# Feed-forward down products as seven block products in two passes over the weights

### What does this kernel compute?

```python
D_MODEL, SEQ, D_FF, CONV_W, DEPTH_2 = 1024, 512, 2816, 3, 2

def conv_ffn(h, w_up, conv_w, conv_b, w_down):
    up = h @ w_up                                   # 512 x 1024 by 1024 x 5632
    up = lax.conv_general_dilated(
        up, conv_w[:, None, :], window_strides=(1,), padding=[(CONV_W - 1, 0)],
        dimension_numbers=('NWC', 'WIO', 'NWC'), feature_group_count=2 * D_FF) + conv_b
    val, gate = jnp.split(up, 2, axis=-1)
    return (jax.nn.silu(gate) * val) @ w_down       # 512 x 2816 by 2816 x 1024

# second_block, for i in range(DEPTH_2):
        x = x + g_m * y                             # y: attention (i = 0), S5 mixer (i = 1)
        h = rms_norm(x, norm_ffn[i]) * (1.0 + sc_f) + sh_f
        x = x + g_f * conv_ffn(h, ffn_w_up[i], ffn_conv_w[i], ffn_conv_b[i], ffn_w_down[i])
```

### What does the change do?

The 4 x 2 tiles of the output become two passes. Pass p takes tokens 128p to 128p+127 and 256+128p to 256+128p+127 as the two block rows, the halves of the 1024 columns as the two block columns, and pairs of inner tiles as the inner two blocks. For each of 11 such pairs, seven products (of the Strassen-Winograd form) are added up in seven PSUM banks instead of eight products. VectorE makes four sums of the activations (128x128) and four of the weights (128x512) for each pair, in two sets of buffers. After the first pass ScalarE copies the seven banks to SBUF and VectorE joins them into four output quadrants during the second pass; after the second pass it joins from the banks. The weights are loaded once for each pass. Of the diff, the buffers, the order of loads, the products, the copies, the sums and the joins:

```diff
+FF_M = FF_T // 2
...
-        out += [[rows(I["ffn_w_down_2"][i], 4 * j, min(4, FF_T - 4 * j), 0, D)] for j in range(6)]
+        out += [[rows(I["ffn_w_down_2"][i], 4 * j, min(4, FF_T - 4 * j), 0, D)] for _ in range(2) for j in range(6)]
...
-    first_tiles = (1, 2, 3, 0) if side else (2, 3, 0, 1)
-    last_unit = {b // 2: i for i in range(FF_T) for b in [2 * (i % depth)]}
+    n_down = 2 * len(kts)
+
+    bank_of = dict(zip(range(1, 8), (2, 3, 4, 5, 6, 7, 0) if side else (4, 5, 6, 7, 0, 1, 2)))
+    last_unit = {b: i for i in range(FF_T) for b in (2 * (i % depth), 2 * (i % depth) + 1)}
+    ends = ((3, 4, 5, 6, 7, 1, 2), (1, 6, 7, 4, 5, 2, 3))
+    quadrants = ((0, 0), (2, 0), (2, 1), (0, 1), (3, 0), (3, 1), (1, 0), (1, 1))
...
+            left_own, right_own = ctx.enter_context(sbuf(nc, "act_sums", [P, 4, P], F32)), ctx.enter_context(sbuf(nc, "weight_sums", [P, 4, 512], F32))
+            act_sums = (left_own[:], silu[:, 0, :].rearrange("p (s n) -> p s n", s=4))
+            weight_sums = (right_own[:], conv[:].rearrange("p b c n -> p (b c) n"))
+            if side:
+                spare = [side.inP[:, 0, :], side.inP[:, 1, :], side.inT[:, 0, :], side.inT[:, 1, :], side.CP[:, 0, :], side.CP[:, 1, :], side.t1[:]]
+            else:
+                own = ctx.enter_context(sbuf(nc, "products_kept", [P, 7, 512], F32))
+                spare = [own[:, n, :] for n in range(7)]
+            kept = dict(zip(range(1, 8), spare))
...
+            def down_chunk(p, m):
+                return 11 + len(kts) * p + m // 2
+
+            def down_rows(p, m):
+                w = k.ring.chunk(down_chunk(p, m))[:, 2 * (m % 2) * D:2 * (m % 2) * D + 2 * D].rearrange("p (k h n) -> p k h n", k=2, h=2)
+                return w[:, 0, 0, :], w[:, 0, 1, :], w[:, 1, 0, :], w[:, 1, 1, :]
+
+            def down_acts(p, m):
+                low, high = slice(P * p, P * p + P), slice(L // 2 + P * p, L // 2 + P * p + P)
+                return out[:, 2 * m, low], out[:, 2 * m + 1, low], out[:, 2 * m, high], out[:, 2 * m + 1, high]
...
-                k.ring.load_ahead(sync, 11 + len(kts) - (2 if side else 0))
+                k.ring.load_ahead(sync, 11 + len(kts) + 3)
                 if side:
                     sync.wait_ge(k.s5_stored, 16 * 64)
                     steps = k.hT[:]
-                    for t in range(LT):
-                        for h in range(2):
-                            p0 = 64 * h + 16 * t
-                            sync.wait_ge(updated, t + 1 + (h if t == LT - 1 else 0))
-                            sync.dma_start(steps[p0:p0 + 16, :, :], k.x[:, t, 512 * h:512 * h + 512]).then_inc(k.rows_moved, 16)
+                    for n, (t, h) in enumerate(quadrants):
+                        if n == 4:
+                            k.ring.load_ahead(sync, 11 + n_down - 2)
+                        p0 = 64 * h + 16 * t
+                        sync.wait_ge(updated, n + 1)
+                        sync.dma_start(steps[p0:p0 + 16, :, :], k.x[:, t, 512 * h:512 * h + 512]).then_inc(k.rows_moved, 16)
+                else:
+                    k.ring.load_ahead(sync, 11 + n_down)
...
+                def product(p, m, i):
+                    a11, a12, a21, a22 = down_acts(p, m)
+                    b11, b12, b21, b22 = down_rows(p, m)
+                    s, w = act_sums[(FF_M * p + m) % 2], weight_sums[(FF_M * p + m) % 2]
+                    left = {1: a11, 2: a12, 3: s[:, 3, :], 4: a22, 5: s[:, 0, :], 6: s[:, 1, :], 7: s[:, 2, :]}[i]
+                    right = {1: b11, 2: b21, 3: b22, 4: w[:, 3, :], 5: w[:, 0, :], 6: w[:, 1, :], 7: w[:, 2, :]}[i]
+                    return pe.matmul(k.ps[:, bank_of[i], :], left, right, start=m == 0, stop=m == FF_M - 1)
+
+                def bank_free(p, i):
+                    if p:
+                        pe.wait_ge(copied, ends[0].index(i) + 1)
+                    elif bank_of[i] in last_unit:
+                        pe.wait_ge(conved, last_unit[bank_of[i]] + 1)
                     else:
-                        for r in range(4):
-                            for t in range(LT):
-                                for n in range(2):
-                                    mm = down(t, 4 * c + r, n, rows_of(c)[:, r, :])
-                    mm.then_inc(k.ring.used, 1)
-                ends = [(c, r) for c in (len(kts) - 2, len(kts) - 1) for r in range(kts[c])]
-                k.ring.wait(pe, 11 + len(kts) - 2)
-                k.ring.wait(pe, 11 + len(kts) - 1)
-                pe.wait_ge(out_done, FF_T)
-                for t in range(LT - 1):
-                    for c, r in ends:
-                        for n in range(2):
-                            mm = down(t, 4 * c + r, n, rows_of(c)[:, r, :])
-                    mm.then_inc(tiles, 1)
-                for n in range(2):
-                    for c, r in ends:
-                        mm = down(LT - 1, 4 * c + r, n, rows_of(c)[:, r, :])
-                    mm.then_inc(tiles, 1)
+                        pe.wait_ge(side.sem["taps_copied"], 16)
+
+                for p in range(2):
+                    k.ring.wait(pe, down_chunk(p, 0))
+                    pe.wait_ge(out_done, 4)
+                    for i in (1, 2):
+                        bank_free(p, i)
+                        for m in range(2):
+                            product(p, m, i)
+                    for m in range(FF_M - 2):
+                        k.ring.wait(pe, down_chunk(p, m))
+                        pe.wait_ge(out_done, 2 * m + 2)
+                        if m >= 2:
+                            product(p, m, 1)
+                            product(p, m, 2)
+                        pe.wait_ge(summed, FF_M * p + m + 1)
+                        for i in (3, 4, 5, 6, 7):
+                            if m == 0:
+                                bank_free(p, i)
+                            mm = product(p, m, i)
+                        mm.then_inc(spent, 1)
+                    k.ring.wait(pe, down_chunk(p, FF_M - 2))
+                    k.ring.wait(pe, down_chunk(p, FF_M - 1))
+                    pe.wait_ge(out_done, FF_T)
+                    pe.wait_ge(summed, FF_M * p + FF_M)
+                    for i in ends[p]:
+                        for m in (FF_M - 2, FF_M - 1):
+                            mm = product(p, m, i)
+                        mm.then_inc(finished, 1)
...
+                for p in range(2):
+                    for c in range(4):
+                        act.wait_ge(spent, (FF_M - 2) * p + 2 * c + 2)
+                        act.sem_inc(k.ring.used, 1)
+                    if p == 0:
+                        if side:
+                            for name in ("cp_stored", "in_stored"):
+                                act.wait_ge(side.sem[name], 16 * 8)
+                        for n, i in enumerate(ends[0]):
+                            act.wait_ge(finished, n + 1)
+                            act.activation(kept[i], k.ps[:, bank_of[i], :], ACT.Copy).then_inc(copied, 1)
+                    else:
+                        act.wait_ge(finished, 8)
+                        act.wait_ge(updated, 4)
+                        act.activation(kept[1], k.ps[:, bank_of[1], :], ACT.Copy).then_inc(copied, 1)
+                    act.wait_ge(finished, 7 * p + 7)
+                    act.sem_inc(k.ring.used, 1)
+                    act.sem_inc(k.ring.used, 1)
...
+                def sums(p, m):
+                    g = FF_M * p + m
+                    a11, a12, a21, a22 = down_acts(p, m)
+                    b11, b12, b21, b22 = down_rows(p, m)
+                    s, w = act_sums[g % 2], weight_sums[g % 2]
+                    k.ring.wait(dve, down_chunk(p, m))
+                    dve.wait_ge(out_done, 2 * m + 2)
+                    if p and m < 2:
+                        dve.wait_ge(finished, ends[0].index(7) + 1)
+                    elif g >= 2:
+                        dve.wait_ge(spent, (FF_M - 2) * p + m - 1)
+                    link(dve.tensor_tensor(s[:, 0, :], a21, a22, ALU.add))
+                    link(dve.tensor_tensor(s[:, 1, :], s[:, 0, :], a11, ALU.subtract))
+                    link(dve.tensor_tensor(s[:, 2, :], a11, a21, ALU.subtract))
+                    link(dve.tensor_tensor(s[:, 3, :], a12, s[:, 1, :], ALU.subtract))
+                    link(dve.tensor_tensor(w[:, 0, :], b12, b11, ALU.subtract))
+                    link(dve.tensor_tensor(w[:, 1, :], b22, w[:, 0, :], ALU.subtract))
+                    link(dve.tensor_tensor(w[:, 2, :], b22, b12, ALU.subtract))
+                    dve.tensor_tensor(w[:, 3, :], w[:, 1, :], b21, ALU.subtract).then_inc(summed, 1)
+
+                def add_rows(t, h, value):
+                    x = k.x[:, t, 512 * h:512 * h + 512]
+                    link(dve.tensor_tensor(value, value, row[:, 512 * h:512 * h + 512], ALU.mult))
+                    dve.tensor_tensor(x, x, value, ALU.add).then_inc(updated, 1)
+
+                def join(i, j, other, op=ALU.add):
```

(77 more changed lines are left out.)

### What does the profiler show before the change?

The page is one execution under the profiler, slowest core; times in us unless marked ns, Lnnn a source line. Parts: engine busy times, 40 slices in busy tenths (PEclk is TensorE's granted clock), DMA queues, the critical chain, the costliest instruction groups (busy, mean ns, idle before and its releaser), DMA issues. The chain is left out here.

```text
span 3725.3 us, 48323 instructions
## 1 busy us (share of the span) xinstructions
PE 3401.7 (91%) x21329; PEld 1687.3 (45%) x21329; DVE 1142.7 (31%) x1977; ACT 599.9 (16%) x1192; POOL 8.0 (0%) x40
## 2 busy tenths in 40 slices
PE   6978999999996988889899899999999977999998
PEld 3557878444444333323333344454444444444443
DVE  2255565432113000000000226644665032222211
ACT  2134322110011000000000212242121012211100
POOL 0000000000000000000000000000000000000000
PEclk9989999999997999999999999999999988999999
DMA  6134444211226999999999521103433234212220
GB/s 239 45 125 169 149 162 162 87 45 45 90 76 269 430 429 431 430 430 428 427 427 430 205 72 63 51 7 80 144 121 138 80 110 162 86 68 68 69 95 34
DMA packets 197654, 668.77 MB, mean 180 GB/s; under 512 B 31048, under 2 KB 95036, under 8 KB 171205
## 3 DMA queue, kind: packets, MB, share of 16 engines
q1 hardware_dynamic: 196456, 665.31, 45.8%
q10 hardware_dynamic: 989, 0.36, 0.0%
HBM read 640.97 MB, written 22.31 MB: 178 GB/s over the span
## 5 line engine op out<-in xcount | busy, mean ns | idle before, releaser
L2718 PE MATMUL banks<-h_T,weight_ring 128*128 128x512 f32 x1408 | 612.7, 596 | 5.9 <-PEq L90 5.9
L2718 PEld LDWEIGHTS banks<-h_T,weight_ring 128*128 128x128 f32 x1408 | 267.5, 191 | 337.7 <-issue 337.7
L2020 PE MATMUL banks<-weight_ring,xe_T 128*64 128x512 f32 x1312 | 296.9, 599 | 41.3 <-DMA weight_ring<-in_exp_w 39.4
L2730 PE MATMUL banks<-weight_ring,ffn_act 128*128 128x512 f32 x704 | 302.5, 592 | 0.0
L2816 DVE SCALAR_TENSOR_TENSOR conv<-banks,cols,conv 128x510 f32<-128x510 f32 (+1 forms) x176 | 131.8, 749 | 341.2 <-ACT conv L2786 336.6
L2730 PEld LDWEIGHTS banks<-weight_ring,ffn_act 128*128 128x128 f32 x704 | 133.8, 190 | 168.4 <-issue 168.4
L2020 PEld LDWEIGHTS banks<-weight_ring,xe_T 128*64 128x64 f32 x1312 | 90.2, 137 | 235.2 <-issue 160.0
L2036 PE MATMUL banks<-weight_ring,hid_T 128*64 128x512 f32 x656 | 146.7, 596 | 9.5 <-DMA weight_ring<-in_exp_w 9.5
L2786 ACT ACTIVATE conv<-banks,cols 128x512 f32<-128x512 f32 x88 | 63.6, 772 | 503.3 <-PE banks L2718 503.3
L2341 PE MATMUL banks<-h_T,weight_ring 128*128 128x512 f32 x320 | 142.0, 597 | 0.0
L2020 PE MATMUL banks<-h_T,xe_T 128*64 128x512 f32 x464 | 105.4, 596 | 17.7 <-DMA h_T<-in_exp_w 17.7
(11 more groups left out here) (579 smaller groups left out, 4135.3 us busy)
## 6 DMA issues: line engine op xcount, KB each, us to landing
weight_ring<-in_exp_w SPq DMA_DIRECT2D x123, 2048.0 KB, 15.7
h_T<-in_exp_w SPq DMA_DIRECT2D x41, 2048.0 KB, 15.7
weight_ring<-in_ada_w SPq DMA_DIRECT2D x24, 2048.0 KB, 8.7
weight_ring<-in_ffn_w_up SPq DMA_DIRECT2D x44, 1024.0 KB, 6.3
expert_out<-in_exp_w SPq DMA_DIRECT2D x19, 2048.0 KB, 19.0
weight_ring<-in_mod_w SPq DMA_DIRECT2D x12, 2048.0 KB, 8.5
weight_ring<-in_ffn_w_down SPq DMA_DIRECT2D x10, 2048.0 KB, 7.8
spare<-in_exp_w SPq DMA_DIRECT2D x9, 2048.0 KB, 20.5
```

The lines of the kernel that those rows point to most:

```text
L2020: mm = pe.matmul(k.ps[64 * half:64 * half + 64, 2 * c + b % 2, :], R.rows[:, e // 2 % 2, kt, (e % 2) * CAP:(e % 2 + 1) * CAP], w[:, r, 512 ...
L2718: mm = pe.matmul(k.ps[:, b + c, :], w[:, c, kt, m * P:m * P + P], hT[:, kt, :], start=kt == 0, stop=kt == 7)
L2730: return pe.matmul(k.ps[:, 2 * t + n, :], out[:, kt, t * P:t * P + P], src[:, n * 512:n * 512 + 512], start=kt == 0, stop=kt == FF_T - 1)
```

### How long did it take before?

| what | value |
|---|---|
| times of three executions | 3725.3, 3729.33, 3726.84 us |
| profiled execution, its span | 3725.3 us |
| TensorE matmul busy | 3401.7 us (91%) |
| VectorE busy | 1142.7 us (31%) |
| ScalarE busy | 599.9 us (16%) |
| down products of both stages (L2730) | 302.5 us, 704 records of 592 ns |
| up products of both stages (L2718) | 612.7 us, 1408 records |
| VectorE operation of 128x1024 (L2841) | 1225 ns |
| DMA traffic | 668.77 MB, mean 180 GB/s |

### What happened to the run time?

Slower: a run takes 0.56% more time than it did.

The changed kernel takes 3748.69 us, the median of four executions (3746.49 to 3752.5); the kernel before, run beside it, took 3726.07 us. The ratio is 1.0056, with a 95% interval from 1.0043 to 1.0070: slower by 0.56%, outside the predicted range.

A forecast was written before the change was run, and what follows sets the result against it. TensorE was taken to bound the down products of both stages; -37.8 (products) + 14 (starts) + 5.6 (tails) + 11 (fourth chunk) + 7.5 (slow clock) = 0.3 us, so no measurable change: 3726 us, range 3712 to 3740.

The forecast's parts named there:

- TensorE bounds the stage, and 44 products fewer save 37.8 us: Down products of both feed-forward stages: gapless on TensorE, 176 cut to 154 per stage at 0.859 us each, -37.8 us.
- VectorE keeps up in the steady state: Down products past the start: a block's eight sums take about 4.1 us on VectorE against 6.0 us of products.
- 7 us of waiting at each start, 6.4 for the first pair's sums and 0.6 for the second's: Start of each stage's down products: VectorE, busy with the convolution, delivers the first sums late; 14 us in all.
- About 11 us for the fourth chunk in the first stage: First stage: 64 small stores delay the fourth chunk's load on the sync engine; TensorE waits about 11 us.
- 2.8 us more of tail per stage: End of each stage: about four more VectorE operations behind the last product, 5.6 us in all.
- 2.5 us of slow clock behind each wait, three waits, 7.5 us: TensorE after each of three waits: half clock (1.2 GHz) costs about 2.5 us each, 7.5 us in all.

### Why was the prediction wrong?

The main cause of the measured outcome is a wait that the prediction did not see. Each pass of the change ends with its last two pairs taken together, so TensorE needs both pairs' sums before it can begin; but there are two sets of sum buffers, and the last pair's set is held by the pair before the previous one until TensorE is done with it. The eight sums (4.2 us) then lie bare on TensorE's path: 4.45 us, four times, 17.8 us. With a third set of buffers for that pair alone, so that the same sums could be made earlier, the ratio to the kernel before fell from 1.0056 to 0.9993, 23.5 us: two of the four waits went, two shrank to 1.75 and 1.48 us, and the products at half clock behind them went too.

Point by point:

- *TensorE bounds the stage, and 44 products fewer save 37.8 us.* Right. With nearly all waits taken out of the second stage (2.5 us left) that stage was 148.2 us where it had been 161.1: 18.9 less of products, 2.3 more of tail, 2.5 of waits, and about 1 us that these leave open.
- *VectorE keeps up in the steady state.* This is the step that failed. It is right as a rate, but it was taken as all there was to say of the sums behind a stage's start, and so the ends of the passes stood in the sum at nothing, where the runs showed 17.8 us of waits and about 9 us of slow clock. A pair's sums took 4.17 us from the first to the last (3645.02 to 3649.19) against 6.0 us of products. The Trainium skill, page "VectorE: DVE Perf Modes", section "The TRN2 errata — SBUF-src ops pay a fixed extra latency per instruction", gives (N+151)/0.96 ns for a float32 addition of two tensors; the trace agrees, with 0.29 us at 128 and 0.69 us at 512 elements. But a rate says nothing about an end: the prediction looked at the start of a stage and at the tail behind it, and never at the point where the loop leaves its rhythm.
- *7 us of waiting at each start, 6.4 for the first pair's sums and 0.6 for the second's.* Right for the first, 6.45 and 6.46 us; the second's sums brought no wait.
- *About 11 us for the fourth chunk in the first stage.* Right in cause, a little large: 8.65 us, and 0.43 us for the sums behind it. The request stood behind 64 stores that took the sync queue 43.75 us; with the request after 32 of them the wait vanished and the stage was 12.2 us shorter.
- *2.8 us more of tail per stage.* A little large: 2.3 us in the second stage, 3.97 against 1.67.
- *2.5 us of slow clock behind each wait, three waits, 7.5 us.* The size came out, the count did not. The size was read in the kernel before, behind 6.25 us without work. But there TensorE worked only 1.97 us after that (from 3254.62), stood still for another 2.68, and ran at half clock for some 5.4 us more from 3259.27 on: the stretch lay behind two gaps and not one, and that its price fitted single gaps was in part luck. There were seven long waits, and 16.1 us of slow products, 2.3 each. Products put into the four end waits alone, which left their length at 4.46 us, held the granted clock at 1.00 where it had been 0.52, and gave back 8.9 us: 2.2 per wait. The Trainium skill, page "TensorE: Matmul & The Clock Gate", section "Part 1: The HAM clock gate (the 'warmup' mystery)", says that the throttled state is the default and activity releases it; the trace agrees, 0.52 behind the idle time and 1.00 when it was filled.

So the sum, 0.3 us where 22.6 were measured, lacked 17.8 us of waits and about 9 us of clock behind them; the other terms together were about 4 us too large, which hid a little of it. The range of 14 us to each side was drawn about the terms that had been listed, and had no room for a wait of a kind that was not on the list. The price of that one missing kind was 0.6% of the time, more than the 0.56% that the change lost.

What stays open is whether the first stage could give as much as the second. With its requests spread between the stores it was 4.7 us shorter than before the change, not 13, and one wait of 4.86 us was left there: the sums that TensorE needed stood behind those of the last pair, which that experiment had put first and whose chunk, the sixth, landed late.

### What carries over to other kernels?

A pipeline with two buffers that keeps up in the middle can still be bare at its ends: walk through the first and the last iterations, and for each loop that changes its order at the end ask which buffers must be full at the same moment. Here two sets of buffers served a loop that at its end needed two full sets while a third pair was still being read. And price a wait of TensorE by its length and by the slow products behind it; here a wait of 4.45 us cost 6.7.

When a consumer becomes faster, look at what stands in front of its loads in the same queue: three chunks that had lasted 82 us lasted 44, the wait at the start among them, and requests that had been harmless behind 64 small stores were late.

### What was not expected of the hardware?

The clock's price was about the same for waits of 4.45 us (2.2 us each, by the run with products in them) as the prediction had read behind idle times of 6.25 and 2.68 us (2.5 us). The small stores, of 8 to 64 KB, held the sync queue for 0.68 us each (43.75 / 64). Together they moved 2.3 MB, little more than one chunk of 2 MB, which lands 7.7 us after its request: what they cost was the place in the queue in front of the loads.
